# Gated feed-forward of a two-layer trunk: 512-column prompt products, sample tokens as stationary rows, and the last modulation weights as VectorE row sums

### What does this kernel compute?

```
def adaln(c, w_ada, b_ada):
    m = jnp.einsum('bd,de->be', jax.nn.silu(c), w_ada) + b_ada
    return jnp.split(m, 6, axis=-1)

def conv_ffn(h, conv_state, w_in, conv_w, conv_b, w_out):
    T = h.shape[1]
    up = jnp.einsum('btd,de->bte', h, w_in)
    padded = jnp.concatenate([conv_state.astype(up.dtype), up], axis=1)
    conv = conv_b + conv_w[0] * padded[:, 0:T]
    for j in range(1, CONV_W):
        conv = conv + conv_w[j] * padded[:, j:j + T]
    u, gate = jnp.split(conv, 2, axis=-1)
    y = jnp.einsum('btf,fd->btd', jax.nn.silu(gate) * u, w_out)
    return y, padded[:, T:]

            h = modulate(rms_norm(x, norm_ffn[i]), sh2, sc2)
            f, cst_new = conv_ffn(h, cst, ffn_w_in[i], ffn_conv_w[i], ffn_conv_b[i], ffn_w_out[i])
            xs[grp] = x + gt2[:, None, :] * f
```

### Which lines change?

The feed-forward's prompt part becomes products of 512 columns, two units to a block. The 32 sample tokens become the stationary operand of fp32 products (weights unsplit as the moving operand, 256 columns), written to four row groups of one PSUM bank by contraction tile modulo 4; ScalarE copies the bank to SBUF, and two fp32 products per block with a folding matrix sum the row groups and turn the result. In a layer's first two blocks the high and low parts are used instead of the raw weights. The sample part of a block runs two blocks early, so the raw weights must have landed by then, and the low part is written after it. The 12 gap blocks of modulation weights become VectorE row sums (8 in the first feed-forward, 4 in the second), and the gaps hold warming products instead.

```diff
-GLA_RIDERS, FFN_RIDERS = list(range(8, 20)), list(range(24, 40))
-GAP_RIDERS = {1: list(range(20, 24)), 2: list(range(40, 44)), 3: list(range(44, 48))}
-ROW_RIDERS = GLA_RIDERS + FFN_RIDERS
-GAP_NO = {i: n for n, i in enumerate(GAP_RIDERS[1] + GAP_RIDERS[2] + GAP_RIDERS[3])}
-GLA_ROWS_DONE, ROWS_DONE = 4 * len(GLA_RIDERS), 4 * len(ROW_RIDERS)
+GLA_RIDERS, FFN_RIDERS, LAST_RIDERS = list(range(8, 20)), list(range(20, 44)), list(range(44, 48))
+ROW_RIDERS = GLA_RIDERS + FFN_RIDERS + LAST_RIDERS
+GLA_ROWS_DONE = 4 * len(GLA_RIDERS)
+FIRST_GATES_DONE, FFN_ROWS_DONE, ROWS_DONE = GLA_ROWS_DONE + 16, GLA_ROWS_DONE + 4 * len(FFN_RIDERS), 4 * len(ROW_RIDERS)
...
+    elif _name[0] in FFN_KINDS:
+        UNITS += [(_b, t, None) for t in range(2)]
...
+        if kind in FFN_KINDS:
+            b = wide % 4
+            wide += 1
...
+WARM_SUMS, WARM_ROOT, WARM_TILE = 8, 20, 10
...
+        act_hi = sb("act_hi", [P, 2, CMAX, TP], F32R, c=f)
+        act_lo = sb("act_lo", [P, 2, CMAX, TP], F32R, c=f)
+        act_s = sb("act_s", [P, 2, CMAX, TS], c=f)
+        h_sf = sb("h_sf", [P, KT, TS], c=f)
+        smp_rows = sb("smp_rows", [P, 2, BC], c=f)
...
+                    if ffn_no(n - 3) is not None and ffn_no(n - 3)[1] == 0:
+                        sp.wait_ge(smp_mm, ffn_no(n - 3)[0] + 1)
...
                 if kind == "down":
-                    s = slice(0, HALF) if half == 0 else slice(HALF, W)
+                    s = slice(0, TP)
                     x_hi, x_lo = act_hi[:, BL[n][2] % 2, k, s], act_lo[:, BL[n][2] % 2, k, s]
                 elif kind == "doutA":
                     s = slice(half * HALF, (half + 1) * HALF)
                     x_hi, x_lo = od_hi[:, k, s], od_lo[:, k, s]
                 else:
-                    s = slice(half * HALF, (half + 1) * HALF)
+                    s = slice(0, TP) if kind == "up" else slice(half * HALF, (half + 1) * HALF)
...
+            def ffn_sample(n):
+                if ffn_no(n) is None:
+                    return
+                count, i = ffn_no(n)
+                kt = block_kt(n)
+                if BL[n][0] == "up":
+                    x = h_sf[:, :, :]
+                else:
+                    _, l, c, b = BL[n]
+                    pe.wait_ge(act_ok, l * FT + C0[c] + CH[c])
+                    x = act_s[:, c % 2, :, :]
+                if count >= 2:
+                    pe.wait_ge(smp_cp, count - 1)
+                if i < 2:
+                    pe.wait_ge(w_lo_ok, n + 1)
+                    parts = [f32(w) for w in w_parts(n)]
+                else:
+                    pe.wait_ge(w_in[n % 3], 16 * (n // 3 + 1))
+                    parts = [wblk(w_raw, n % 3, kt)]
+                for term, w in enumerate(parts):
+                    for k in range(kt):
+                        j = k % 4
+                        ins = mm(ps[TS * j:TS * (j + 1), 6 + i % 2, 0:BC], x[:, k, :], w[:, k, :],
+                                 start=(term == 0 and k < 4), stop=(term == len(parts) - 1 and k + 4 >= kt), skip_group_check=True)
+                ins.then_inc(smp_mm, 1)
+
+            def ffn_fold(n):
+                if ffn_no(n) is None:
+                    return
+                count, i = ffn_no(n)
+                pe.wait_ge(smp_cp, count + 1)
+                if i >= 2:
+                    pe.wait_ge(*freed(LAST_U[n - 2]))
+                for t in range(2):
+                    ins = mm(ps[:, 4 + i % 2, t * TS:(t + 1) * TS], smp_rows[:, i % 2, t * P:(t + 1) * P], fold, start=True, stop=True)
+                ins.then_inc(fold_ok, 1)
...
+            def keep_warm(n, bank):
                 for _ in range(n):
-                    mm(ps[:, 3, 0:P], tile, tile, start=True, stop=True)
+                    mm(ps[:, bank, 0:P], ident, ident, start=True, stop=True)
 
             def stats(which):
-                riders = GAP_RIDERS[which]
-                ada_mm(riders[0])
-                ada_mm(riders[1])
+                keep_warm(WARM_SUMS, 7)
                 pe.wait_ge(acc_ok, 6 * which + 7)
+                if which == 2:
+                    pe.wait_ge(*freed(LAST_U[BN[("down", 0, 3, 3)]]))
                 column_sums(acc, True, False)
                 pe.wait_ge(sq_ok, KT * which + KT)
                 column_sums(sq[:, (KT - 1) % 2, :], False, True).then_inc(sums_ok, 1)
-                ada_mm(riders[2])
-                pe.wait_ge(*freed({1: LAST_U[BN[("gout", 3)]], 2: LAST_U[BN[("down", 0, 3, 3)]], 3: LAST_U[BN[("doutB", 0)]]}[which]))
-                keep_warm(WARM_GAP, ident[:, :])
...
                         name = (kind, l, c, b)
+                        n = BN[name]
+                        u0, u1 = block_units(name)
                         if name in KMAJOR:
-                            first_after(1 + 2 * l, name, 2 + 2 * l)
+                            first_block(name, 2 + 2 * l)
+                            ffn_sample(n)
+                            ffn_sample(n + 1)
+                            continue
+                        unit(u0)
+                        if n == FFN_START[l] + 1:
+                            ffn_fold(n - 1)
+                            ffn_fold(n)
+                            ffn_sample(n + 1)
+                            unit(u1)
+                            ffn_fold(n + 1)
                         else:
-                            units(block_units(name))
+                            ffn_fold(n + 1)
+                            unit(u1)
+                        ffn_sample(n + 2)
...
+            def sample_copy(n):
+                if ffn_no(n) is None:
+                    return
+                count, i = ffn_no(n)
+                act.wait_ge(smp_mm, count + 1)
+                if count >= 2:
+                    act.wait_ge(fold_ok, count - 1)
+                act.copy(smp_rows[:, i % 2, :], ps[:, 6 + i % 2, 0:BC]).then_inc(smp_cp, 1)
...
-                            u = FIRST_U[n] + 2 * t
+                            u = FIRST_U[n] + t
                             x = up[:, t, :]
+                            rows, smp = ps[:, U_BANK[u], 0:TP], ps[:, 4 + ffn_no(n)[1] % 2, t * TS:(t + 1) * TS]
                             act.wait_ge(unit_done, u + 1)
                             act.wait_ge(conv_ok, 2 * l + 2 + max(l * 2 * FT, tile - 1))
-                            act.copy(x[:, 2:2 + HALF], ps[:, U_BANK[u], 0:HALF]).then_inc(evac_a, 1)
-                            act.wait_ge(unit_done, u + 2)
-                            b1 = ps[:, U_BANK[u + 1], :]
-                            act.copy(x[:, 2 + HALF:2 + TP], b1[:, 0:PB])
-                            act.copy(x[:, TP + 4:T + 4], b1[:, PB:HALF])
+                            act.copy(x[:, 2:2 + TP], rows)
                             act.copy(x[:, TP + 2:TP + 4], conv_c[:, 6 * l + 4:6 * l + 6, ft])
-                            ends = b1[:, PB - 2:PB - 2 + 2 * TS].rearrange("p (g t) -> p g t", g=2)[:, :, 0:2]
-                            act.copy(new_conv[:, ft, :].rearrange("p (g t) -> p g t", g=2), ends).then_inc(evac_a, 1)
-                            act.wait_ge(evac_a, U_EVAC[u + 1])
+                            act.copy(new_conv[:, ft, 0:2], rows[:, TP - 2:TP])
+                            act.wait_ge(fold_ok, ffn_no(n)[0] + 1)
+                            act.copy(x[:, TP + 4:T + 4], smp)
+                            act.copy(new_conv[:, ft, 2:4], smp[:, TS - 2:TS]).then_inc(evac_a, 1)
+                            act.wait_ge(evac_a, U_EVAC[u])
...
+                if ffn_no(n) is not None and ffn_no(n)[1] >= 2:
+                    dve.wait_ge(smp_mm, ffn_no(n)[0] + 1)
...
+                for grp, c in ((0, slice(0, TP)), (1, slice(TP, T)))[0:2 - sub]:
...
-                first, last = GAP_RIDERS[which][0], GAP_RIDERS[which][-1]
-                l, b = ADA_ORDER[first]
-                t = slice(2 * b, 2 * b + 8)
-                dve.wait_ge(ada_sel_ok, ada_count(last))
-                TT(ada[:, l, t, :], ps[:, 7, 0:16].rearrange("p (t g) -> p t g", g=2),
-                   b_ada[:, l, t, None].broadcast_to([P, 8, 2]), ALU.add).then_inc(ada_ok, 4)
...
+                if half is None:
+                    n, t, _ = UNITS[u]
+                    dve.wait_ge(fold_ok, ffn_no(n)[0] + 1)
+                    smp = ps[:, 4 + ffn_no(n)[1] % 2, t * TS:(t + 1) * TS]
+                    pieces = [(0, 0, TP, src[:, 0:TP]), (1, TP, T, smp)]
...
-                            if l == 0 and ub >= 2 and t >= j:
-                                ada_rows()
+                            for _ in range(2 - j if t >= j and rows_from <= ub < rows_to else 0):
+                                ada_rows((FFN_ROWS_DONE, ROWS_DONE)[l])
```

More of the change, by code:

```diff
@@ L51 @@
 ADA_ORDER = [(0, 4 * (i % 2) + i // 2) for i in range(8)] + [(0, b) for b in range(8, NADA)] + [(1, b) for b in range(NADA)]
-GLA_RIDERS, FFN_RIDERS = list(range(8, 20)), list(range(24, 40))
-GAP_RIDERS = {1: list(range(20, 24)), 2: list(range(40, 44)), 3: list(range(44, 48))}
-ROW_RIDERS = GLA_RIDERS + FFN_RIDERS
```

(132 more changed lines are left out.)

36 lines of the change are left out of this document (10 added, 26 removed).

### What did one profiled run look like?

How to read it: one execution, slowest core, us unless ns; L and a number is a source line. 1 busy time by engine, 2 the same in 40 slices (tenths; PEclk the granted TensorE clock), 3 DMA queues, 4 the chain that set the end, 5 groups by cost and what they waited for, 6 DMA issues and landing times.

```text
span 1448.4 us, 26844 instructions
## 1 busy us (share of the span) xinstructions
PE 1420.6 (98%) x11292; PEld 1328.7 (92%) x11292; DVE 884.4 (61%) x1418; ACT 646.2 (45%) x1419; POOL 81.1 (6%) x127
## 2 busy tenths in 40 slices
PE   7999999999999999999999999999999999999999
PEld 5888877989999999999998887879899999999999
DVE  4577676566676866868555555465765555455454
ACT  4543333346555255242455555553555552552421
POOL 0000000120000000000300000000200000000000
PEclk8999999999999999999999999999999999999999
DMA  9434333432332533534722222112422213213213
GB/s 382 152 117 142 131 123 130 167 132 96 115 126 95 196 121 104 199 103 135 267 86 89 76 73 94 66 58 81 175 88 88 88 67 109 87 68 106 78 61 106
DMA packets 34388, 172.95 MB, mean 119 GB/s; under 512 B 3899, under 2 KB 6075, under 8 KB 22364
## 3 DMA queue, kind: packets, MB, share of 16 engines
q1 hardware_dynamic: 21356, 118.52, 23.2%
q0 software_dynamic: 12912, 52.71, 10.1%
HBM read 163.31 MB, written 7.91 MB: 118 GB/s over the span
## 4 chain that ended last, share of the span: by engine, by line
PE 74%; ACT 1%; DVE 1%; POOL 1%; issue 1%; POOLq 0%; DVEq 0%; ACTq 0%
PE ps L555 23%; PE ps L557 22%; PE ps L556 22%; PE ps L933 1%; PE ps L975 1%; PE ps L887 1%; POOL acc L479 1%; PE ps L953 1%; PE ps L593 1%; PE ps L657 0%; ACT w_hi L1034 0%; PE ps L968 0%; PE ps L897 0%; PE ps L662 0%; PE ps L929 0%
## 5 line engine op out<-in xcount | busy, mean ns | idle before, releaser
L555 PE MATMUL ps<-h_hi,w_hi 128*128 128x272 f32 x2080 | 609.6, 293 | 8.0 <-DVE h_lo L1513 3.3
L557 PE MATMUL ps<-h_hi,w_lo 128*128 128x272 f32 x2080 | 603.6, 290 | 0.0
L556 PE MATMUL ps<-h_lo,w_hi 128*128 128x272 f32 x2080 | 600.1, 288 | 0.0
L555 PEld LDWEIGHTS ps<-h_hi,w_hi 128*128 128x128 f32 x2080 | 393.4, 189 | 21.5 <-issue 11.6
L556 PEld LDWEIGHTS ps<-h_lo,w_hi 128*128 128x128 f32 x2080 | 393.9, 189 | 1.2 <-issue 1.2
L557 PEld LDWEIGHTS ps<-h_hi,w_lo 128*128 128x128 f32 x2080 | 392.9, 189 | 0.0
L1451 DVE TENSOR_TENSOR w_lo<-w_raw,w_hi 128x2048 fp32r<-128x2048 f32 (+2 forms) x109 | 226.6, 2079 | 94.9 <-ACT w_hi L1034 87.3
L1034 ACT CAST w_hi<-w_raw 128x2048 fp32r<-128x2048 f32 (+2 forms) x109 | 188.3, 1727 | 215.2 <-PE ps L557 174.7
L556 PE MATMUL ps<-act_lo,w_hi 128*128 128x272 f32 (+1 forms) x704 | 203.9, 290 | 0.0
L555 PE MATMUL ps<-act_hi,w_hi 128*128 128x272 f32 (+1 forms) x704 | 203.3, 289 | 0.0
L557 PE MATMUL ps<-act_hi,w_lo 128*128 128x272 f32 (+1 forms) x704 | 203.2, 289 | 0.0
(11 more groups left out here) (262 smaller groups left out, 1659.9 us busy)
## 6 DMA issues: line engine op xcount, KB each, us to landing
w_raw<-in_wst SPq DMA_DIRECT2D x73, 1024.0 KB, 4.8
w_raw<-in_wst SPq DMA_DIRECT2D x28, 768.0 KB, 4.2
a_raw<-in_ada_r POOLq DMA_DIRECT2D x32, 512.5 KB, 4.2
a_raw<-in_ada_g POOLq DMA_DIRECT2D x24, 512.0 KB, 3.5
a_gap<-in_ada_w POOLq DMA_DIRECT2D x12, 1024.0 KB, 8.5
a_pro<-in_ada_w SPq DMA_DIRECT2D x8, 1024.0 KB, 18.1
w_raw<-in_wst SPq DMA_DIRECT2D x8, 512.0 KB, 3.7
xT<-in_xT SPq DMA_DIRECT2D x4, 544.0 KB, 6.6
```

The lines of the kernel that those rows point to most:

```text
L555: mm(out, lhs_hi, rhs_hi, start=first, stop=False)
L556: mm(out, lhs_hi, rhs_lo, start=False, stop=False)
L557: return mm(out, lhs_lo, rhs_hi, start=False, stop=last)
```

### How fast was the old version?

| | before |
|---|---|
| measured, median of 3 runs | 1450.36 us (1449.5 to 1451.62) |
| profiled execution, its own time | 1450.19 us |
| span of the profiled execution | 1448.4 us |
| TensorE products, busy | 1420.6 us (98%), 11292 records |
| VectorE, busy | 884.4 us (61%) |
| ScalarE, busy | 646.2 us (45%) |
| GpSimd, busy | 81.1 us (6%) |
| TensorE share of the chain that ended last | 74%, of it 67% on the three product lines |
| granted TensorE clock, mean | 0.993 |

### What happened to the run time?

Change in run time: +4.1%.

The changed kernel takes 1509.22 us (median of 4 runs, 1508.93 to 1510.47) against 1449.93 us before (4 runs, 1449.11 to 1451.62). The ratio is 1.0411, 95% interval 1.0398 to 1.0424: 59 us slower. The profiled spans are 1507.1 and 1448.4 us, 58.7 us apart, so the two traces can be compared stage by stage.

A forecast was written before the change was run, and what follows sets the result against it. TensorE was taken to bound the kernel, never idling in the feed-forwards. The terms summed as 1450 - 95 + 117 + 3 - 8 = 1467 us, lowered to 1463 for overlap at the borders; 8 times in 10 between 1432 and 1492.

The forecast's parts named there:

- what a 512-column product costs: Feed-forward prompt products: 3168 of 512 columns at 0.215 to 0.227 us each, saving 77 to 115 us, taken as 95.
- the prediction's own sum of 1467 us: Whole kernel: 1450 - 95 + 117 + 3 - 8 = 1467 us, before settling on 1463 as most likely.
- the 12 ns that a 272-column product carries beyond that rate: Feed-forward prompt products: if each keeps these 12 ns, a 512-column product takes 0.227 us and the total is 719 us.
- The added products: On TensorE: sample parts at about 1.1 us a set and 76 folds at 0.45 us, together 117 us.
- overlap at the borders: At the folds: overlap with neighbours should trim their cost, making 1463 us likelier than 1467.
- New waits: Folds waiting on ScalarE's copies and fuller VectorE queues in the first feed-forward: 0 to 10 us, taken as 3.
- VectorE's 56%: In the feed-forwards: VectorE, 56% busy, has room for the twelve added blocks of row sums.
- The gaps: Set by the chain from sums of squares to first modulated tile, so taking products out of them gives little.
- selection products and shorter VectorE work: Selection products after the gaps and shorter VectorE work per tile: give back some 8 us.
- The other side: Whole kernel: about 1435 us if 512-column products run at 0.215 us and samples and folds overlap; chance of faster 0.30.

### Why was the prediction wrong?

The prediction was 1463 us, 1432 to 1492, with 0.63 on slower. The kernel took 1509.22 us. The direction was right, the size was not.

**The main cause of the loss.** TensorE was the limit before and after, and the change gave it more work. The 32 sample tokens cost 124 us as stationary rows of fp32 products, with their folds. Taking them out of the prompt's products, where they had been 32 of every 544 columns, and making those products wider gave back only 62 us, and the first blocks of the feed-forwards 3 us. With the sample products, copies and folds left out, the kernel took 1404.4 us instead of 1509.2, and its second feed-forward 373.3 us instead of 435.0, which is half of the 124.

**The step that failed: what a 512-column product costs.** The prediction took it at 0.215 to 0.227 us and a saving of 95 us (77 to 115). Measured were 0.2325 us and a saving of 62 us, below the whole range; that is 33 of the 42 us by which the prediction's own sum of 1467 us was short. It read 0.215 from an fp32 product that stood among the others, 0.86 us for four passes, and let the 12 ns that a 272-column product carries beyond that rate either vanish or stay fixed. They did neither: a 512-column product carries 18 ns beyond it. Run alone behind the kernel's end, fp32r products took 0.117, 0.125, 0.175 and 0.228 to 0.230 us for 256, 272, 384 and 512 columns, while an fp32 pass over 512 took 0.2145 and bf16 0.216. An fp32r column costs 0.45 to 0.46 ns, a column of an fp32 pass or of bf16 about 0.42. The fp32 product was the wrong row to borrow from. Two widths of fp32r stood in the trace of before, 256 columns at 0.119 us and 272 at 0.126, both 0.46 ns a column or a little more. Extended by columns they give 0.237 us and a saving of some 48 us. So the measured 62 us lie between what that extension gives and the 77 us of a fixed cost, and the prediction had left out the lower side. With each 512-column product issued as two of 256, the kernel took 1517.4 us, 8 more: going from 256 to 512 columns is worth no more than that.

The Trainium skill, TensorE: Matmul & The Clock Gate, section "Back-to-back issue gap", gives N / 2.4 + 2.5 ns for the isolated gap of warm products of N columns. By that formula the 512-column products would have taken 216 ns and saved some 115 us, an estimate from that page and the 0.1261 us of before. The bf16 products of this case, run alone behind the kernel's end, agree with it (0.216 us at 512 columns, 0.109 at 256). The fp32r products do not (0.228 to 0.233, and 0.117), and the measurement decides. The same section states a sustained 131 ns for 512 columns in a stream of loads and products; no group here came near that, with a weight load before every product.

**The added products were priced well, a little low.** Predicted were 117 us: 1.1 us a sample part, 0.45 us a fold. Measured were 1.18 us for six or eight tiles, 0.75 us for four, and 0.445 us a fold, together 124 us. With the folds alone left out, both feed-forwards lost 16.8 to 16.9 us, 33.7 together, where the prediction had 34. The 4 us by which overlap at the borders was to trim this did not come. A six-tile sample part costs as much as one of eight. That fits the four row groups: its products go there by tile modulo 4, and two of the groups still hold two; no run tested it.

**New waits.** The prediction allowed 3 us (0 to 10) for folds waiting on ScalarE's copy and for a fuller VectorE. There were none: pitches, sample parts, folds and the first blocks add up to the whole of both feed-forwards. The prediction took VectorE's 56% from the second feed-forward; in the first, where 8 of the 12 added blocks of row sums went, it was 71% busy before and 79% after (500 to 600 us). The VectorE limit is close, though. Once the sample part was taken out and blocks became shorter, TensorE waited 12.5 us for low parts of weights and lost 6 us more at a granted clock of 0.50, and the first feed-forward gained 39 us where the second gained 62.

**The gaps.** The gaps, where a norm waits for its sums, were held to be set by the chain through the norm, and so they are: the one ahead of the second feed-forward took 9.3 us before and after, with warming products in the place of modulation products. Of the 8 us that were to come back from selection products and shorter VectorE work, 3 to 4 did, in the first block of each feed-forward, where tiles came 1.61 us apart instead of 1.77.

**The other side.** A faster kernel, about 1435 us, was expected if 512-column products ran at 0.215 us and the sample work cost only 100 us. It was 0.2325 us and 124 us.

With the measured terms in place of its own the prediction's sum holds: 1450 - 62 + 124 - 3 = 1509 us.

### What carries over to other kernels?

When the engine is full, price a reshaped product from products of its own type, and not by a product of another type. Give it two bounds: the cost grows wholly with the columns, or a part of it stays fixed. Here they gave savings of 48 and 77 us, and 62 came; doubling the width from 256 to 512 columns was worth 8 us in 1509. A few leftover columns on a wide product are cheap. Before moving them to products of their own, compare columns times the time per column (3168 times 32 columns at 0.46 ns, 47 us here) with the number of excursions times what one costs between its neighbours (76 times 1.6 us).

### What did the runs show of the hardware that was not expected?

- An fp32r product costs some 6 to 7% more than one of bf16 or an fp32 pass, at a granted clock of 1.00 and with the other engines quiet: 0.228 to 0.230 us against 0.216 and 0.2145 us for 512 columns. In the feed-forwards it was 0.2325 us, whatever the other engines and the DMA did. A stationary of 32 columns in place of 128 does not change it (0.230 us). At a granted clock of 0.50 the same 512 columns took 0.427 us, and not twice 0.228. Why fp32r streams slower at the full clock was not settled.
- Eight fp32 sample products in four row groups added 1.18 us between fp32r products, and a second set behind the first 0.9 us. So some 0.3 us fall on the switch to such an excursion and back, an estimate from these two.
- After 3 us of idle time TensorE's granted clock fell to 0.50 for a stretch (1504 to 1506 us) and was back at 1.00 from 1508 us on.
